# Turning the normalised rows of two token groups through DRAM on VectorE instead of on TensorE, with some later orders

**Profiler page.** How to read it: one execution, slowest core, us unless ns; L and a number is a source line. 1 busy time by engine, 2 the same in 40 slices (tenths; PEclk the granted TensorE clock), 3 DMA queues, 4 the chain that set the end, 5 groups by cost and what they waited for, 6 DMA issues and landing times.

```text
span 913.5 us, 14964 instructions; the slowest of 8 cores (907.1 to 913.5 us)
## 1 busy us (share of the span) xinstructions
PE 870.5 (95%) x4962; PEld 431.1 (47%) x4962; DVE 441.0 (48%) x708; ACT 336.0 (37%) x599; POOL 209.2 (23%) x285
## 2 busy tenths in 40 slices
PE   3988999999999999699999999999999999999997
PEld 2656654554445444354444434444444444444444
DVE  4775536775667657474463331453124631343232
ACT  3664435663637445242143221333013320233311
POOL 5163322545064433443400010001000010000200
PEclk9998999999999999899999999999999999999999
DMA  9999836125343426798899742212112221300011
GB/s 178 166 172 219 157 70 215 50 74 145 131 125 81 123 80 175 145 210 163 163 207 166 183 121 88 96 65 52 70 61 78 74 55 65 106 11 1 1 49 47
DMA packets 61030, 101.30 MB, mean 111 GB/s; under 512 B 3549, under 2 KB 28893, under 8 KB 60940
## 3 DMA queue, kind: packets, MB, share of 16 engines
q1 hardware_dynamic: 45532, 69.68, 25.2%
q0 software_dynamic: 15280, 30.41, 22.3%
q10 hardware_dynamic: 144, 0.26, 0.1%
HBM read 100.83 MB, written 30.37 MB: 144 GB/s over the span
## 4 chain that ended last, share of the span: by engine, by line
PE 72%; DMA 16%; DVE 4%; issue 2%; POOL 2%; SPq 2%; ACT 1%; DVEq 0%; POOLq 0%; ACTq 0%
PE ps L918 23%; PE ps L980 20%; PE ps L441 10%; DMA arena<-w_in 4%; PE ps L578 4%; DMA arena<-h2t 4%; DMA arena<-h2d 3%; PE ps L502 3%; PE ps L525 2%; PE ps L970 2%; PE ps L438 1%; PE ps L439 1%; DMA h2t<-arena 1%; PE ps L537 1%; DMA arena<-sth 1%
## 5 line engine op out<-in xcount | busy, mean ns | idle before, releaser
L918 PE MATMUL ps<-arena 128*128 128x512 bf16 x1024 | 222.0, 379 | 0.0
L980 PE MATMUL ps<-arena 128*128 128x512 bf16 x960 | 209.9, 381 | 2.0 <-DVE arena L1883 2.0
L441 PE MATMUL ps<-arena 128*128 128x512 bf16 x672 | 154.3, 379 | 3.5 <-DVE arena L1600 3.5
L918 PEld LDWEIGHTS ps<-arena 128*128 128x128 bf16 x1024 | 100.0, 98 | 121.0 <-issue 0.9
L980 PEld LDWEIGHTS ps<-arena 128*128 128x128 bf16 x960 | 94.2, 98 | 117.0 <-issue 5.1
L1856 DVE TENSOR_TENSOR arena<-arena 128x512 bf16<-128x512 f32 x128 | 88.0, 689 | 110.5 <-ACT arena L1378 110.5
L1378 ACT ACTIVATE arena<-ps 128x512 f32<-128x512 f32 x128 | 76.4, 597 | 143.8 <-PE ps L918 139.7
L1989 POOL TENSOR_SCALAR arena<-arena 128x1 f32<-128x1 f32 (+3 forms) x67 | 16.2, 241 | 460.6 <-ACT arena L1391 408.9
L1391 ACT ACTIVATE arena<-arena 128x1024 bf16<-128x1024 f32 (+3 forms) x35 | 36.1, 1031 | 196.0 <-DVE arena L1883 160.6
L441 PEld LDWEIGHTS ps<-arena 128*128 128x128 bf16 x672 | 64.0, 98 | 78.4 <-issue 5.6
L1883 DVE SCALAR_TENSOR_TENSOR arena<-ps,arena 128x1024 f32<-128x1024 f32 x15 | 19.3, 1284 | 103.9 <-PE ps L980 103.9
(11 more groups left out here) (176 smaller groups left out, 922.7 us busy)
## 6 DMA issues: line engine op xcount, KB each, us to landing
arena<-xp SPq DMA_DIRECT2D x32, 512.0 KB, 7.0
arena<-w_in POOLq DMA_DIRECT2D x8, 1024.0 KB, 26.0
x1d<-arena SPq DMA_DIRECT2D x16, 512.0 KB, 3.8
arena<-w_up POOLq DMA_DIRECT2D x8, 1024.0 KB, 15.6
arena<-x1d SPq DMA_DIRECT2D x16, 512.0 KB, 4.2
y_p<-arena SPq DMA_DIRECT2D x15, 512.0 KB, 2.9
h2d<-arena SPq DMA_DIRECT2D x16, 256.0 KB, 3.1
arena<-sth SPq DMA_DIRECT2D x16, 256.0 KB, 5.2
```

The costliest lines, as they stand in the source:

```text
L441: i = h.matmul(ps[:, b, :], lhsT=w, rhs=H[:, k, 0:512], start=(k == 0), stop=(k == 7))
L918: i = h.matmul(ps[:, b, :], lhsT=W[:, k, c:c + 128], rhs=h2[hT_of(g)][:, 0:16, k, :], start=(k == 0), stop=(k == 7))
L980: i = h.matmul(ps[0:rows, b + half, :], lhsT=aT[:, f, 128 * t:128 * t + rows], rhs=wdn[f][:, half * 512:(half + 1) * 512], start=(f == 0), ...
```

**Timings so far.**

- time, median of 3 runs (range): 918.28 us (914.08 to 918.79)
- profiled execution: time / span of its slowest core: 915.02 / 913.5 us
- PE busy: 870.5 us (95%)
- VectorE (DVE) busy: 441.0 us (48%)
- ScalarE (ACT) busy: 336.0 us (37%)
- GpSimd (POOL) busy: 209.2 us (23%)
- chain that ended last: PE 72%, DMA 16%, DVE 4%

**Computes.**

```python
h = _rmsnorm(x, g_mix)                       # x: 2048 x 1024 a core (+16 meta, +16 samples)
z = h @ w_in                                 # -> u | q | f | v | og | ga | gb
# A: trailing means of u, w_pool, w_a        B: gated recurrence on q, f, v, gate og, w_b
x = x + (sigmoid(ga) * A + sigmoid(gb) * B) @ w_out
h2 = _rmsnorm(x, g_mlp)
x = x + square(relu(h2 @ w_up)) @ w_down     # y = _rmsnorm(x, g_final)
```

**Change tried.** For groups 2 and 3 the rows are normalised with their features reordered (ScalarE), turned in 32x32 blocks by VectorE (`x_turn`), stored to a new DRAM tensor (`store_x`), loaded back transposed (`load_x`) over the place of v and sog, and multiplied by g_mix into hT: five slices on ScalarE, three on VectorE. Group 1 keeps TensorE's transposes, in slightly different places. Besides: the pooled samples' products come two units later, two of the four turns of h2 of group 0 come later, `h2_scale` of group 0 comes earlier, the states of samples are updated one unit later, loads at the start and at the MLP's start are reordered, and the first out-projection of group 3 runs both halves for six slices of its input before it waits for the last two.

```diff
             def f_unit(g, m):
                 if m == 0:
-                    h.wait_ge(S["hT"], xi(g, 3))
+                    if g == 1:
+                        h.wait_ge(S["hT"], xi(1, 3))
+                    else:
+                        h.wait_ge(S["hTs"], 2 * (g - 1))
...
+            def o_first():
...
+                for ks in (range(6), range(6, 8)):
+                    for half in range(2):
+                        for k in ks:
+                            if half == 0:
+                                h.wait_ge(S["mrg"], gi(3, k))
...
# TensorE, first_recurrence_and_a
                 r_a(0, 1)
-                sample_pool()
                 rows_out(u_s, 0)
                 ga_unit(0, 1)
                 ya_unit(0, 0)
                 r_o(0, 1)
-                sample_pool_turned()
                 ga_unit(0, 2)
                 r_p(0)
                 r_a(0, 2)
                 ya_unit(0, 1)
+                sample_pool()
                 ga_unit(0, 3)
                 r_o(0, 2)
+                sample_pool_turned()
...
# TensorE, recurrence_and_a and b_and_samples: four times
-                if g < 3:
-                    xt_next(g + 1, 0)
+                if g == 0:
+                    xt_next(1, 0)
...
# ScalarE
+            def hT_scale(g, k):
+
+                if k == 0:
+                    h.wait_ge(Sh2l[g], 64)
+                i = h.activation(out=hT[g % 2][:, k, 0:512].rearrange("p (a n) -> p a n", a=16), in_=xl[:, :, k, :], func=AF.Copy, scale=gmix[:, k:k + 1])
+                if k == 4:
+                    i.then_inc(S["hTs"], 1)
...
# ScalarE, b_and_samples
                 gb_ev(g, 4)
+                gb_ev(g, 5)
                 if st is not None:
                     sample_cast(st + 4)
-                gb_ev(g, 5)
+                    hT_scale(g + 1, 0)
+                gb_ev(g, 6)
                 if st is not None:
                     sample_cast(st + 5)
-                gb_ev(g, 6)
+                    hT_scale(g + 1, 1)
+                    hT_scale(g + 1, 2)
                 gb_ev(g, 7)
                 if st is not None:
-                    sample_cast(st + 6)
+                    hT_scale(g + 1, 3)
+                    hT_scale(g + 1, 4)
...
# VectorE
+            def x_turn(g, t):
+
+                if t == 0:
+                    h.wait_ge(S["gb_mm"], gi(g - 2, 7))
+                h.wait_ge(S["xn"], xni(g, t))
+                h.transpose(out=xblk[g % 2][t], in_=xn[t % 2]).then_inc(S["hB"], 1)
+
+            def hT_scale(g, ks):
+
+                if ks[0] == 5:
+                    h.wait_ge(Sh2l[g], 64)
+                for k in ks:
+                    i = h.tensor_scalar(out=hT[g % 2][:, k, 0:512].rearrange("p (a n) -> p a n", a=16), in0=xl[:, :, k, :], scalar1=gmix[:, k:k + 1], scalar2=None, op0=ALU.mult)
+                if ks[-1] == 7:
+                    i.then_inc(S["hTs"], 1)
...
# VectorE, recurrence_and_a
                 smb(k + 3)
+                if g == 3:
+                    h2_turn(0, 2)
                 A_ev(k + 3)
                 norm1(k + 2)
                 ya_ev(g, 3)
                 norm2(k + 2)
                 T_(k + 3)
                 ya_ev(g, 4)
+                if g == 3:
+                    h2_turn(0, 3)
...
# VectorE, b_and_samples, behind yb_ev(g, m)
-                    if g < 3 and m in (0, 4):
-                        hT_ev(g + 1, 2 + m // 4)
-                    if g == 3 and 1 < m < 6:
-                        h2_scale(0, range(2 * m - 4, 2 * m - 2))
...
+                    if st is not None and m == 0:
+                        x_turn(g + 1, 3)
                     if st is not None and m in (5, 6):
+                        hT_scale(g + 1, (5,) if m == 5 else (6, 7))
+                    if st is not None and m in (3, 4):
                         sample_kv(st + 1 + m)
+                    if st is not None and m in (6, 7):
+                        sample_kv(st + m)
+                    if g == 3 and m < 4:
+                        h2_scale(0, range(2 * m, 2 * m + 2))
...
# VectorE, main loop, between pool_end and q_
-                if g == 3:
-                    h2_turn(0, 2)
...
-                if g == 3:
-                    h2_turn(0, 3)
                 recurrence_and_a(g)
...
# SyncE
+            def store_x(g, t):
+                h.wait_ge(S["hB"], xbi(g, t))
+                r0 = 512 * (g - 2) + 128 * t
+                h.dma_start(out=xbd[r0:r0 + 128, :], in_=xblk[g % 2][t]).then_inc(Sxb, 16)
+
+            def load_x(g):
+
+                h.wait_ge(Sxb, 64 * (g - 1))
+                h.wait_ge(S["ob"], obi(4 * g - 1))
+                src = xbd[512 * (g - 2):512 * (g - 1), :].rearrange("(a j) (r n) -> r j a n", a=16, r=4)
+                for r in range(4):
+                    h.dma_start(out=xl[lane(r)].rearrange("p a k n -> p a (k n)"), in_=src[r]).then_inc(Sh2l[g], 16)
...
# SyncE, groups 1 and 2
+                    load_r(g, 3)
                     store_s0(st)
-                    load_r(g, 3)
+                    store_x(g + 1, 3)
                     store_s0(st + 1)
+                    load_s0(st + 4)
+                    load_x(g + 1)
                     store_s0(st + 2)
-                    load_s0(st + 4)
+                    load_s0(st + 5)
                     store_s0(st + 3)
-                    for i in range(5, 8):
-                        load_s0(st + i)
+                    load_s0(st + 6)
+                    load_s0(st + 7)
```

More of the change, by code:

```diff
@@ L36 @@
     "row", "scast", "sosT", "rt", "foldA", "d_yA", "d_sq1", "d_sq2",
-    "const", "xn0", "hT", "hB", "scan", "dlt", "kt", "qt", "v_", "sgate", "pstep", "pooled", "hist", "plc", "us_", "plS", "Ev", "AT", "Tst",
+    "const", "xn0", "hT", "hB", "hTs", "scan", "dlt", "kt", "qt", "v_", "sgate", "pstep", "pooled", "hist", "plc", "us_", "plS", "Ev", "AT", "Tst",
     "Smb", "red", "ob", "ya", "t2", "oadd", "x_sqd", "h2g", "fold1", "fold", "foldb", "skv", "fin", "yas", "ybs",
@@ L127, in build_program @@
     h2d = nc.dram_tensor("h2d", [2064, 1024], BF16, kind="Internal").ap()
+    xbd = nc.dram_tensor("xbd", [1024, 1024], BF16, kind="Internal").ap()
     h2t = nc.dram_tensor("h2t", [2080, 1024], BF16, kind="Internal").ap()
@@ L139, in build_program @@
         Sy = [es.enter_context(nc.semaphore(f"y_out{i}")) for i in range(4)]
+        Sxb = es.enter_context(nc.semaphore("xb_out"))
         Shr = [es.enter_context(nc.semaphore(f"hr_in{i}")) for i in range(2)]
@@ L225, in build_program @@
         ktT = [keep(512, BF16).rearrange("p (h n) -> p h n", h=4) for i in range(2)]
-        v = keep(2048, BF16).rearrange("p (t n) -> p t n", t=4)
-        sog = keep(2048, BF16).rearrange("p (t n) -> p t n", t=4)
+        o_v = take(8192)
+        v = view(o_v, 2048, BF16).rearrange("p (t n) -> p t n", t=4)
+        sog = view(o_v + 4096, 2048, BF16).rearrange("p (t n) -> p t n", t=4)
+        xl = view(o_v, 4096, BF16).rearrange("p (a k n) -> p a k n", a=16, k=8)
         o_pt = take(4224)
@@ L280, in build_program @@
         h2 = [view(o_h[i], 17 * 256, BF16).rearrange("p (a k n) -> p a k n", a=17, k=8) for i in range(2)]
+        xblk = [[view(o_h[i] + 2048 * j, 1024, BF16) for j in range(4)] for i in range(2)]
         hrow = [[view(o_h[i] + 2048 * j, 1024, BF16) for j in range(2)] for i in range(2)]
@@ L307, in rsi @@
         def rsi(g, t):
-            return 4 * g + t + 2 if g else {0: 1, 1: 2, -1: 3, 2: 4, 3: 5}[t]
+            return 4 * g + t + 2 if g else {0: 1, -1: 2, 1: 3, 2: 4, 3: 5}[t]
         def sqi(g, t):
-            return 4 * g + t + 1 if g else {0: 1, 1: 2, -1: 3, 3: 4}[t]
+            return 4 * g + t + 1 if g else {0: 1, -1: 2, 2: 3, 3: 4}[t]
         def ti(g, t):
@@ L351, in hbi, with xbi @@
         def hbi(g, t):
-            return 4 * g + t + 1
+            return 8 + 4 * g + t + 1
         def hri(g, t):
             return 16 * (2 * g + t // 2 + 1)
+        def xbi(g, t):
+            return 4 * (g - 2) + t + 1
         def hT_of(g):
@@ L454, in f_first @@
                     for m in range(4):
-                        if half == 0 and m == 1:
-                            xt(0, 2)
                         if half == 0 and m == 2:
+                            xt(0, 3)
                             h.wait_ge(S["f2_in"], 16)
-                        if half == 0 and m == 3:
-                            xt(0, 3)
                         if half == 1 and m == 0:
@@ L579, in o_unit @@
                 i.then_inc(S["o_mm"], 1)
+            def o_first():
+                to = []
+                for half in range(2):
+                    b, free = banks.one(("o", 3, 0, half), S["oadd"], gi(3, half))
+                    to.append(b)
+                    for f in free:
+                        h.wait_ge(*f)
+                for ks in (range(6), range(6, 8)):
+                    for half in range(2):
+                        for k in ks:
+                            if half == 0:
+                                h.wait_ge(S["mrg"], gi(3, k))
```

(134 more changed lines are left out.)

**Predicted.** TensorE, busy for 95% of the span, was taken to bound the kernel; 25.6 us gone (transposes, two waits with their clock, small gains) against 16 us of new waits gave about 9 us faster: 909 us, range 897 to 921.

**After the run.** The kernel now needs 1.7% more time.

The changed kernel takes 931.45 us (median of 5 runs) against 918.28 us before: ratio 1.0166, 95% interval 1.0142 to 1.0190, so slower by 1.7%. The profiled execution took 929.92 us; its slowest core spans 928.4 us.

A forecast was written before the change was run, and what follows sets the result against it.

The forecast's parts named there:

- 2 us a group: Groups 1 and 2: the load of turned rows queues ahead of the sample states, estimated to cost 2 us a group.
- the three others that it named: Waits charged with clock: pool state (3.4 us), group 3's q products (2.9 us), and the new h2 wait (2 us).
- 6.7 us wait for the pool state and its clock: At the start: the 6.7 us wait for the samples' pool state goes, with 3.4 us of clock.
- 7.0 us wait for the q products: Group 3: the 7.0 us wait, with VectorE behind the third turn of h2, goes, with 2.9 us of clock.
- The late turn of h2: Group 3: fourth turn moves to 407.7 us, landing 25 to 30 us later; TensorE waits about 10 us, loses 2 us clock.
- the 3.6 us put down: Groups 2 and 3: removing 64 transposes saves at most 4.9 us, by estimate 3.6, since they overlap their neighbours.
- The strongest way to a slower end: h2 load still takes 46 us, TensorE waits some 25 us, sample states 5 us a group: 930 us; slower 0.14.

The follow-up runs named there:

- the later orders alone: The changed kernel with groups 2 and 3 turned by TensorE and VectorE out of PSUM again, nothing else undone: 915.39 us, ratio 1.0001 to the kernel before.

**Why the prediction was right or wrong.**

The forecast was 909 us; the kernel takes 931.45 us. Between the forecast of 9.6 us faster and the 13.0 us by which the stretches grew (sums of medians of the cores) lie 22.6 us: 10.1 of them in the ends of groups 1 and 2, 8.4 at the start, 2.8 in the transposes, 1.6 in group 3 and 1.0 in the rest, less 1.3 us by which the late load of h2 cost less than forecast.

**The main cause.** Turning the normalised rows of groups 2 and 3 through DRAM makes the ends of groups 1 and 2 longer than the transposes that it saves. With that part alone taken back and all later orders kept, the kernel takes 915.39 us, 1.0001 of the time before; with it, 1.0166. The stretch from a group's first B product to its out-projection takes 27.2 us without the way through DRAM and 34.6 and 35.7 us with it (medians of the cores): 15.9 us for the two groups, less 0.8 us that TensorE saves ahead of them. Some 5 us of each are waits (5.1 us in group 1 on the slowest core), and the lower clock behind them makes 16 matmuls take 5.16 us instead of 3.62 us.

**The step that failed most: "2 us a group" for the load of the turned rows, queued ahead of the sample states.** No row stood behind this estimate. The mechanism was there, but the size was not and it was not the only one: the two stretches grew by 6.2 and 7.9 us against the kernel before, and by 7.4 and 8.5 us against the later orders alone. Three things were missed. The forecast counted only the state's delay, but the rows have a deadline of their own: the last tile's turn, store and load take 13 us and the scaling behind them 8 us, while TensorE is ready for the result some 16 us after the turn. With the sixth state loaded ahead of the rows, the wait for the state went, but TensorE waited 8.6 us behind ScalarE for the turned rows instead of 10.0 us in the two earlier places (medians of the cores, both groups), and the time fell by only 0.5%. Second, taking the transposes away brings TensorE earlier to the same deadline, by some tenths of a us. Third, no clock was charged to these waits, though the same forecast charged it to the three others that it named: the clock is 0.77 in the ten us around the second of them, and 1.00 in the kernel without the way through DRAM.

**The other failed step: that the 6.7 us wait for the pool state and its clock, 10.1 us, would go.** Only 1.7 us of the start went. The clock's share, 3.4 us, was too high to begin with: it was read off ten us of which the wait itself fills 3.6, and a TensorE that stands loses nothing to a low clock; from the end of the wait at 71.6 us to 75 us it lost 1.7 us. And the wait hid another: ScalarE, in the same place, now stands 5.7 us for the first x rows of group 1, and TensorE 4.9 us behind it (slowest core). Loading these rows first brings the pool state late again, by 1.9 to 4.2 us over the cores, and the kernel takes 929.93 us. The DMA engines are full there (share 1.05), so the order chose who waits, and 4.9 us of wait and 1.4 us of clock stayed.

**What held: group 3.** The 7.0 us wait for the q products and the low clock behind it went, 8.3 us by the stretch that held them (forecast 9.9). The late turn of h2 cost 10.7 us (forecast 12): landing 28 us after the turn on the slowest core (forecast 25 to 30), TensorE waiting 8.4 to 12.6 us (forecast 10). Issuing that load ahead of 2 MB of x rows brought the median wait from 10.2 to 6.8 us and the ratio from 1.0166 to 1.0105; the landing then still comes 21.9 us after the turn (median of the cores), 15.0 us of it the load itself. So the later orders were worth nothing: the gain of group 3 was spent in group 3.

**The transposes** were worth less than the 3.6 us put down: the stretches ahead of the two ends fell by 0.4 us each, for half of them, and what the other half saved lies in ends that wait.

**The strongest way to a slower end** was put at 930 us, with 25 us for h2 and 5 us a group. That the time came out there is luck: TensorE waited 8.4 to 12.6 us for h2 and not 25, while the groups cost 6.2 and 7.9 us and 8.4 us of the gain at the start did not come.

**What stays open.** The slowest core of the changed kernel also waits 4.3 us for down weights, and its first MLP group takes 117.5 us against a median of 111.5 us. This wait is 0.4 to 4.3 us where it shows; whether the earlier loads of x1 or the late start of these weights brings it was not tried. Nor was an earlier turn of the last 128 rows in groups 1 and 2, so whether the trip could be made to fit is not shown.

**What to carry to other kernels.**

Before a short job of the bounding engine is handed to a longer way through memory, write down when the last input is ready and when the result is first read: here 64 transposes of at most 4.9 us were exchanged for a 13 us trip, with 5 to 8 us of scaling behind it, that began some 16 us before the result is read (the last turn stands 4.3 us behind the group's first B product, the first read 20.0 us behind it in the kernel without the trip), and it delayed other loads on its queue besides. Charge each new wait with the clock that it costs, not only those that it removes. And a removed wait is worth only what is left until the next waiter in the same place: look what the other engines would be standing for, above all where the DMA engines are already full.

**What the runs showed that was not expected.**

The clock behind a wait can cost about as much as the wait. In group 1's tail on core 3 the waits are 3.3 and 0.8 us, and the tail is 34.7 us against 27.2 us with the later orders alone, where two tiles' transposes are still in it: 7.5 us for 4.1 us of waits. In the kernel before, waits of 0.4 and 1.3 us stand in the same place on that core, with the clock at 1.00.

The order of two loads in one queue changed the sum of the waits little (10.0 and 8.6 us over both groups, medians of the cores; 9.9 and 10.1 us on the slowest cores), but it changed which engine stood: VectorE for the sample state, or ScalarE for the turned rows.
